# A hybrid decoder layer: the sample group's attention over its memory spread over the query pass, the attention and a two-pass output projection

## What was changed

- Query pass: the transposes of the sample queries and prompt keys are put behind single slabs, and VectorE scores the first 5 of the 16 key tiles there, a quarter of a tile behind each slab.
- Attention: 8 more key tiles are scored, one every two steps instead of one every step.
- Output projection: now two passes of 32 slabs (256 prompt tokens; then 256 prompt tokens and the 8 samples), the weight loaded twice. In the first pass the last 3 key tiles are scored, the samples' softmax is made (slabs 9 to 14), and the 16 value tiles are multiplied, two behind each of the slabs 15 to 22. The sum of squares moves from GpSimd to ScalarE and VectorE; the first half's norm is made and applied during the second pass.
- Three cache slots become a ring of six tiles for keys and values, and each large load is issued behind a given slab.

```diff
+        RING0 = XH + 2 * NC * GN[0] * 4
+        ring = [at(f"ring{k}", [P, D], F32, RING0 + k * D * 4) for k in range(4)]
+        assert XL <= RING0 and RING0 + 4 * D * 4 <= H0
         top[0] = H0
-        cache = more("cache", [P, 3, D])
+        ring += [more(f"ring{k}", [P, D]) for k in (4, 5)]
+        q_wide1 = more("q_wide1", [P, D])
...
-        g_o = Gemm("o", plain(i["xa_wo"], 2, 0), DB // 2, 2, SL, NC, x_high, x_low)
-
-        gemms = [g_wk, g_wv, g_lx, g_ly, g_qkv, g_z, g_bg, *g_out, *g_q, g_o]
+        O_GROUP = [1, 0]
+        g_o = [Gemm("o0", plain(i["xa_wo"], 2, 0), DB // 2, 2, SL, NC, x1_high, x1_low, tokens=slice(0, GN[1])),
...
+
+        SCORE0 = 10
+        SCORED = 5
+        LATE = 3
+        K_TURN0 = 18
+        VALUE0 = 15
+        VALUED = VALUE0 + B * MT // 2
+        WEIGH0 = 6
...
+            for t in range(3):
+                from_slab(g_q[0], 1 + 3 * t)
+                load_keys(t)
...
+            from_slab(g_q[1], 4)
+            load_query(0)
+            from_slab(g_q[1], 7)
+            load_prompt_keys(1)
+            pool.wait_ge(sem("x_mid"), 64)
+            pool.wait_ge(sem("norm_low"), 2 * NC)
+            from_slab(g_q[1], 10)
+            load_query(1)
+            for t in range(3, RN):
+                from_slab(g_q[1], 13 + 3 * (t - 3) + t // 5 * 3)
+                load_keys(t)
+                if t == 4:
+                    pool.wait_ge(sem("s_scored"), MT)
+                    load_query(2)
+            for t in range(RN, 2 * B * MT):
+                k = t - B * MT
+                b = (t - 3) // 2
+                if t == RN:
+                    from_slab(g_q[1], 25)
+                if t == RN + 1:
+                    from_slab(g_q[1], 28)
+                if t % 2 and t > RN + 1 and b < B:
+
                     pool.wait_ge(sem("s_scored"), (b - 1) * MT)
-                pool.dma_start(q_wide[b % 2], q_mid[b:b + 1, :].to_broadcast([P, D])).then_inc(sem(f"q_wide{b % 2}"), 16)
-                for c in range(MT):
-                    if b:
-                        pool.wait_ge(sem("s_scored"), (b - 1) * MT + c + 1)
-                        pool.dma_start(cache[:, c, :], i["cache_mem_k"][0, b, c * P:(c + 1) * P].rearrange("m h d -> m (h d)")).then_inc(sem(f"cache{c}"), 16)
-            for k in range(B * MT):
-                if k < 3:
-                    pool.wait_ge(sem("s_scored"), B * MT)
+                    load_query(b)
+                if k < 0:
+                    pool.wait_ge(sem("s_scored"), t - RN + 1)
+                    load_keys(t)
                 else:
-                    pool.wait_ge(*after("s_valued", k - 2))
-                pool.dma_start(cache[:, k % 3, :],
-                               i["cache_mem_v"][0, k // MT, k % MT * P:(k % MT + 1) * P].rearrange("m h d -> m (h d)")).then_inc(sem(f"values_in{k % 3}"), 16)
-            pool.wait_ge(*after("s_o_low", 1))
-            sum_squares(g_o, g_o.block0, xa_out)
+                    if k < RN:
+                        pool.wait_ge(sem("s_scored"), t - RN + 1)
+                    else:
+                        pool.wait_ge(*after("s_valued", k - RN + 1))
+                    load_values(k)
...
+                    query_row(3)
+                if K_TURN0 < p <= K_TURN0 + NC // 2:
+                    key_turned(p - K_TURN0 - 1)
...
+            for p in range(SLABS):
+                split_high(g_o[0], 0, p + SPLIT)
+                if p == 11:
+                    sample_exponentials()
+                if p == VALUED:
+                    sample_rows()
+                if p == VALUED + 2:
+                    sample_high()
+                if p % SL == SL - 1:
+                    take_o(0, p // SL)
+            for p in range(SLABS):
+                if p + SPLIT < SLABS:
+                    split_high(g_o[1], 0, p + SPLIT)
+                else:
+                    first_high(p + SPLIT - SLABS)
+                if p == 3:
+                    post_root(2)
+                if p == 8:
+                    act.wait_ge(sem("x_mid"), 64)
+                    act.wait_ge(sem("s_scored"), B * MT)
+                    load_x(0)
+                    load_x(1)
+                if p % SL == SL - 1:
+                    take_o(1, p // SL)
...
+                if SCORE0 <= p < SCORE0 + SCORED * XH_:
+                    sample_score((p - SCORE0) // XH_, (p - SCORE0) % XH_)
...
-            EARLY = 2
             for t in range(TT):
                 row_max(0, t)
                 if t:
                     normalize(0, t - 1)
             normalize(0, TT - 1)
-            for k in range(EARLY):
-                sample_scores(k)
             for h in range(XH_):
                 for t in range(TT):
                     if h + 1 < XH_:
                         row_max(h + 1, t)
-                    if h * TT + t + EARLY < B * MT:
-                        sample_scores(h * TT + t + EARLY)
+                    if t % 2:
+                        sample_scores(SCORED + (h * TT + t) // 2)
                     n = h * DC + t
                     dve.wait_ge(sem("pv_high"), n + 1)
-                    dve.tensor_tensor(x_low[:, n, 0:SEQ], ps[:, 6 + n % 2, :], x_high[:, n, 0:SEQ].bitcast(F32), ALU.subtract).then_inc(sem("pv_low"), 1)
+                    dve.tensor_tensor(x1_low[:, n], ps[:, 6 + n % 2, GROUP[1]], x1_high[:, n].bitcast(F32), ALU.subtract)
+                    dve.tensor_tensor(x0_low[:, n, 0:SEQ // 2], ps[:, 6 + n % 2, SEQ // 2:SEQ], x0_high[:, n, 0:SEQ // 2].bitcast(F32),
+                                      ALU.subtract).then_inc(sem("pv_low"), 1)
...
+            for p in range(SLABS):
+                split_low(g_o[0], 0, p + SPLIT)
+                for n in range(p * 3 // 2, (p + 1) * 3 // 2):
+                    if n < LATE * XH_:
+                        sample_score(B * MT - LATE + n // XH_, n % XH_)
+                if p == 10:
+                    sample_max()
+                if p == 12:
+                    sample_probs()
+                if p in (13, 14):
+                    sample_spread(p - 13)
+                if p == VALUED + 3:
+                    sample_low()
+                if p % SL == 0 and p:
+                    add_o(0, p // SL - 1)
+            for p in range(SLABS):
+                if p + SPLIT < SLABS:
+                    split_low(g_o[1], 0, p + SPLIT)
+                if p == 0:
+                    add_o(0, DB - 1)
+                if p == 2:
+                    post_mean(2)
+                if p == 4:
+                    post_rstd(2)
+                    dve.wait_ge(sem("acc_taken"), g_o[0].block0 + DB)
+                if p % SL == 0 and p:
+                    add_o(1, p // SL - 1)
+                if 0 <= p - WEIGH0 < NC:
+                    weigh_o(0, p - WEIGH0)
...
             def post_normed(kp):
 
                 for c in (2 * kp, 2 * kp + 1):
-                    w = NORM["norm_xa_post"] + c
-                    ins = dve.scalar_tensor_tensor(xa_out[:, c], xa_out[:, c], par[:, w:w + 1], ssum[:], ALU.mult, ALU.mult)
-                ins.then_inc(sem("xa_weighed"), 1)
-                dve.wait_ge(sem("xa_weighed"), kp + 1)
+                    weigh_o(1, c)
...
+                if p >= 9 and p % 8 == 1:
+                    query_turn(p // 8 - 1)
...
+                if p == 1:
+                    query_turn(3)
+                if K_TURN0 <= p < K_TURN0 + NC // 2:
+                    key_turn(p - K_TURN0)
...
-            for k in range(B * MT):
-                b, m = k // MT, k % MT
-                pe.wait_ge(sem(f"values_in{k % 3}"), 16 * (k // 3 + 1))
+
+            def sample_value(k):
+                b, m, t = k // MT, k % MT, B * MT + k
+                pe.wait_ge(sem(f"ring{t % RN}"), 16 * (t // RN + 1))
                 for h in range(XH_):
-                    ins = pe.matmul(ps[0:B, 4 + h, :], spread[:, m, b, h, :], cache[:, k % 3, h * DC * P:(h + 1) * DC * P],
+                    ins = pe.matmul(ps[0:B, 2 + h + h // 2 * 2, :], spread[:, m, b, h, :], ring[t % RN][:, h * DC * P:(h + 1) * DC * P],
                                     start=k == 0, stop=k == B * MT - 1)
                 ins.then_inc(sem("s_valued"), 1)
-            pe.wait_ge(*after("os_rows", 1))
-            for c in range(NC):
-                ins = pe.transpose(ps[:, 2, c * B:(c + 1) * B], os_rows[0:B, c * P:(c + 1) * P], ident[0:B, 0:B])
-            ins.then_inc(sem("os_turned"), 1)
-            pe.wait_ge(*after("s_o_low", 1))
-
-            gemm(g_o)
-            pe.wait_ge(sem("acc_taken"), g_o.block0 + DB - 1)
-            pe.wait_ge(sem("sq"), 3 * (DB - 1))
-            bank = g_o.acc(DB - 2) * 4
-            for k, v in enumerate((ssum[:], sq[:, 0], sq[:, 1])):
+
+            for p in range(SLABS):
+                slab(g_o[0], p, ready=(sem("pv_low"), KS * (p + 1)) if p < SL else None)
+                if p == 9:
+                    pe.wait_ge(sem("s_scored"), B * MT)
+                    for m in range(MT):
```

(184 more changed lines are left out.)

94 lines of the change are left out of this document (30 added, 64 removed).

## The computation

```python
def cross_attn(xn, mk, mv, p):
    B, L, _ = xn.shape
    q = (xn @ p['xa_wq']).reshape(B, L, XA_HEADS, XA_HEAD_DIM)      # 4 heads of 512
    s = jnp.einsum('blhd,bmhd->bhlm', q.astype(F32), mk.astype(F32)) * (XA_HEAD_DIM ** -0.5)
    pr = jax.nn.softmax(s, axis=-1)
    o = jnp.einsum('bhlm,bmhd->blhd', pr.astype(mv.dtype), mv).reshape(B, L, XA_WIDTH)
    return o @ p['xa_wo']

# in the layer, between the mixer and the SwiGLU
c = cross_attn(rmsnorm(x, p['norm_xa_pre']), mk, mv, p)
x = x + rmsnorm(c, p['norm_xa_post'])
f = swiglu(rmsnorm(x, p['norm_ffn_pre']), p)
```

## Baseline

| | |
|---|---|
| time, median of 3 | 3389.95 us (3389.52 to 3390.63) |
| the profiled execution's own time | 3392.68 us |
| its span in the trace | 3391.1 us |
| TensorE busy | 3197.7 us, 94% |
| VectorE busy | 1897.3 us, 56% |
| ScalarE busy | 1317.2 us, 39% |
| GpSimd busy | 195.6 us, 6% |
| mean granted clock of TensorE | 0.973 |
| DMA | 426.96 MB, mean 126 GB/s |

### One profiled run, no edit

How to read it: one execution, slowest core, us unless ns; L and a number is a source line. 1 busy time by engine, 2 the same in 40 slices (tenths; PEclk the granted TensorE clock), 3 DMA queues, 4 the chain that set the end, 5 groups by cost and what they waited for, 6 DMA issues and landing times.

```text
span 3391.1 us, 60586 instructions
## 1 busy us (share of the span) xinstructions
PE 3197.7 (94%) x24434; PEld 3024.4 (89%) x24434; DVE 1897.3 (56%) x2631; ACT 1317.2 (39%) x1920; POOL 195.6 (6%) x236
## 2 busy tenths in 40 slices
PE   7999999998799799998899689999999999999997
PEld 5789999997589799996299589999999999999997
DVE  4534234424766547746212788888888885322323
ACT  5433233325333445433022455555555554321222
POOL 0000000001231000001111000000000000000011
PEclk9999999999799999999999899999999999999999
DMA  7553333322200445767723333343333334432323
GB/s 257 170 186 93 87 93 93 92 82 66 70 6 1 141 159 186 227 210 273 267 85 101 116 112 117 112 121 118 118 118 112 121 118 142 142 113 93 100 94 126
DMA packets 434854, 426.96 MB, mean 126 GB/s; under 512 B 21499, under 2 KB 396556, under 8 KB 426719
## 3 DMA queue, kind: packets, MB, share of 16 engines
q1 hardware_dynamic: 419802, 345.07, 33.1%
q0 software_dynamic: 12352, 69.55, 5.8%
q10 hardware_dynamic: 2576, 10.62, 0.9%
HBM read 391.48 MB, written 33.95 MB: 125 GB/s over the span
## 4 chain that ended last, share of the span: by engine, by line
PE 81%; DVE 8%; issue 4%; DMA 3%; ACT 2%; POOL 2%; POOLq 0%; ACTq 0%; SPq 0%; DVEq 0%
PE ps L2292 21%; PE ps L2714 14%; PE ps L2543 9%; PE ps L2683 8%; PE ps L2685 8%; PE ps L2684 8%; PE ps L2289 4%; PE ps L2638 2%; DVE w_low L1489 1%; DMA cache<-in_cache_mem_k 1%; PE ps L2440 1%; ACT w_high L896 1%; PE ps L2471 1%; DVE cache L1991 1%; PE ps L2344 1%
## 5 line engine op out<-in xcount | busy, mean ns | idle before, releaser
L1489 DVE TENSOR_TENSOR w_low<-w_raw,w_high 128x1024 fp32r<-128x1024 f32 x324 | 396.6, 1225 | 751.4 <-ACT w_high L896 751.1
L2683 PE MATMUL ps<-set_high,w_hi 128*128 128x260 f32 x2464 | 701.5, 285 | 15.0 <-DVE set_low L2106 9.0
L2685 PE MATMUL ps<-set_high,w_lo 128*128 128x260 f32 x2464 | 699.2, 284 | 0.0
L2684 PE MATMUL ps<-set_low,w_hi 128*128 128x260 f32 x2464 | 699.2, 284 | 0.0
L896 ACT ACTIVATE w_high<-w_raw 128x1024 fp32r<-128x1024 f32 x324 | 343.0, 1060 | 715.7 <-PE ps L2292 375.6
L2683 PEld LDWEIGHTS ps<-set_high,w_hi 128*128 128x128 f32 x2464 | 467.0, 190 | 17.6 <-DVE set_low L2106 9.4
L2685 PEld LDWEIGHTS ps<-set_high,w_lo 128*128 128x128 f32 x2464 | 467.9, 190 | 0.0
L2684 PEld LDWEIGHTS ps<-set_low,w_hi 128*128 128x128 f32 x2464 | 466.6, 189 | 1.2 <-issue 1.2
L2292 PE MATMUL ps<-x_high,w_high 128*128 128x260 f32 x2080 | 418.4, 283 | 5.5 <-DVE w_low L1489 4.5
L2292 PE MATMUL ps<-x_low,w_high 128*128 128x260 f32 x2080 | 418.1, 283 | 0.0
L2292 PE MATMUL ps<-x_high,w_low 128*128 128x260 f32 x2080 | 417.2, 282 | 0.0
(11 more groups left out here) (477 smaller groups left out, 5602.9 us busy)
## 6 DMA issues: line engine op xcount, KB each, us to landing
w_raw<-in_w_in SPq DMA_DIRECT2D x96, 512.0 KB
raw<-in_ffn_w_up SPq DMA_DIRECT2D x176, 256.0 KB, 2.9
raw<-in_ffn_w_gate SPq DMA_DIRECT2D x176, 256.0 KB, 3.2
raw<-in_ffn_w_down SPq DMA_DIRECT2D x176, 256.0 KB, 2.9
w_raw<-in_w_out SPq DMA_DIRECT2D x64, 512.0 KB
w_raw<-in_xa_wq SPq DMA_DIRECT2D x64, 512.0 KB
w_raw<-in_xa_wk SPq DMA_DIRECT2D x32, 512.0 KB
w_raw<-in_xa_wv SPq DMA_DIRECT2D x32, 512.0 KB
```

Of the source, the lines that this page charges most:

```text
L1489: dve.tensor_tensor(w_low[:, slot], w_raw[:, (g.slab0 + jj) % RAW], w_high[:, slot].bitcast(F32), ALU.subtract).then_inc(sem("w_low_ready" ...
L2683: pe.matmul(ps[:, bank, 0:HALF], high, set_high[:, kp, x], start=kp == 0, stop=False)
L2684: pe.matmul(ps[:, bank, 0:HALF], high, set_low[:, kp, x], start=False, stop=False)
L2685: ins = pe.matmul(ps[:, bank, 0:HALF], low, set_high[:, kp, x], start=False, stop=kp == KP - 1)
```

## On the chip

About level: a run takes 0.24% less time than it did.

| | before | after |
|---|---|---|
| time, median | 3388.16 us (3383.13 to 3396.55) | 3380.63 us (3375.20 to 3386.97) |
| ratio of the times | | 0.9976, 95% interval 0.9968 to 0.9983 |
| span of the profiled execution | 3391.1 us | 3381.7 us |
| TensorE busy | 3197.7 us | 3200.7 us |
| VectorE busy | 1897.3 us | 1947.3 us |

The change makes the kernel faster by 0.24%, some 8 us, where 30 were forecast. Times are medians; what is read from a trace is of one profiled execution.

The account below looks back on a forecast made before the run. Between query pass and output projection TensorE was held not busy, the waits running through key loads and VectorE. 4 + 18 + 4 + 7 - 3 = 30 us off 3389.95 gives 3360 us, range 3343 to 3376.

Parts of the forecast that it names:

- transposes moved into the query pass: From 1539.6 to 1551.4 us only transposes and copies are made; inside the query pass they cost TensorE about their own time: 4 us off.
- the attention and the samples' softmax: Attention with samples' softmax falls from 92.9 to 75 us, 18 off; the 4 us behind the samples' value matmuls also go.
- the norm: Behind the projection: the 3.41 us reciprocal covers half the tokens, half the weighting's 11.4 us is done earlier; 7 us off.
- waits in the output passes: Output projection: 3 us added for waits on value tiles.
- the projection inside them: Output projection stays at 184.7 us, since its columns are the same in number.
- TensorE's own work: In the attention: score matmuls 30 us, value matmuls 28, transposes a few, about 62 us.
- The term for VectorE: In the attention, VectorE still hands over each step and keeps eight key tiles, so 75 us expected against about 62.
- The rival of the forecast: Value tiles at most 1 MB per 7.8 us; ten take 78 us in a 52 us stretch; about 3400 us; slower 0.04.

Follow-up runs that it names:

- the light scoring: Changed kernel with the eight key tiles of the attention scored over 8 of 512 columns a head, other products left out; 3370.57 us, ratio 0.9941 to the kernel before.

## Review

### Why the prediction was right in its direction and wrong in its size

The forecast was 3360 us (3343 to 3376), 30 us below the time before; measured were 3380.63, a ratio of 0.9976. It was a sum of four pieces: 4 us from transposes moved into the query pass, 22 from the attention and the samples' softmax, 7 from the norm, less 3 for waits in the output passes. In the traces the same four pieces are 4.9, 14.5 and 3.2 us saved, and 10.9 lost: 11.6 us in all instead of 30.

**The steps that failed.** Three terms had the wrong size. The attention was expected to take 75 us, and took 82.5. The output passes were to lose 3 us, and lost 10.9; the projection inside them was held to be unchanged, and was not, and the samples' softmax and transposes moved into them were put at nothing. The norm was to save 7 us, and saved 3.2. A fourth cost had no term at all: what the new key loads would meet at the end of the query pass, where they cost TensorE a wait of 10.8 us. That the transposes' term came out near its size in spite of this was luck.

**The main causes of the small gain are a pile of loads at the end of the query pass, VectorE's scoring in the attention, and what was added to the output passes.** With the late key loads held until the query pass was over, the kernel took 3371.91 us (ratio 0.9947), 8.7 us less than the changed one. With the eight key tiles of the attention scored over 8 of 512 columns, it took 3370.57 us (0.9941), 10.1 us less. With the samples' probabilities made one weight split earlier, and the last block squared before the next stage's split, it took 3376.11 us (0.9963), 4.5 us less. With all three it took 3358.57 us (0.9915). That this is nearly the 3360 us of the forecast is in part chance: its four pieces are 12.6, 24.3 and 3.7 us saved and 6.6 lost, where 4, 22, 7 and 3 were forecast, and most of the scoring in the attention is left out of it.

**The pile of loads.** The forecast looked for late tiles only in the output passes. GpSimd's queue, after the change (start us, us, instruction):

```profile
1528.12 1.05 POOL L690 DMA_DIRECT2D ring<-in_cache_mem_k  x2 [8.69 <-PE ps L2654]
1529.16 0.53 POOL L697 DMA_DIRECT2D q_wide<-q_mid  x1
1529.68 0.53 POOL L690 DMA_DIRECT2D ring<-in_cache_mem_k  x1
1536.89 0.53 POOL L690 DMA_DIRECT2D ring<-in_cache_mem_k  x1 [6.68 <-DVE s_scores L1988]
```

Four loads of 1 MB (three key tiles and a spread query row) go out within 2 us, a fifth follows. Only the first of them waits for a slab: from the ninth key tile on, the loads wait for a scored tile alone, and for all but the fifth that tile had been scored by then. From 1530 to 1547 us the queues moved (packets, MB, share of 16 engines):

```profile
GB/s 443 335 296 405 270 366 405 347 328 308 313 349 388 460 383 412 373 410 388 407 436 415 434 390 436 451 402 405 405 431 451 395 412 381 376 361 361 371 349 347
DMA packets 2027, 6.54 MB, mean 385 GB/s; under 512 B 124, under 2 KB 1386, under 8 KB 1386
...
q0 software_dynamic: 720, 5.24, 76.7%
q1 hardware_dynamic: 1306, 1.29, 22.5%
```

The engines were full (a mean share of 0.99). GpSimd's queue carried 5.24 MB in 720 packets (7.3 KB each) and had 76.7% of the time, the weights' queue 1.29 MB in 1306 packets (1 KB each). The Trainium skill, "DMA: Bandwidth & Descriptors", section "Queues, rings and completion order", states that each engine takes the queues in turn, a packet at a time. The two shares agree in direction, since the queue with the larger packets has the larger one; but the page counts several descriptors to a packet, and no run here shows whether the profile's packets are those, or changed their size.

The 512 KB slab of the output weight landed at 1547.1. No matmul needed it before the projection at 1632.6. But ScalarE and VectorE took their work in program order, and the split of that slab stood ahead of the scaling of the last query block (`q_t`), for which all scores wait: TensorE stood still for 10.8 us.

```profile
1547.14 1.06 ACT L923 ACTIVATE w_high<-w_raw 128x1024 fp32r<-128x1024 f32 x1 [9.53 <-DMA w_raw<-in_xa_wo]
...
1548.23 1.23 DVE L1548 TENSOR_TENSOR w_low<-w_raw,w_high 128x1024 fp32r<-128x1024 f32 x1 [9.36 <-ACT w_high L923]
1549.37 0.68 DVE L1978 TENSOR_TENSOR q_t<-ps,xsum 128x512 f32<-128x512 f32 x1
...
1550.11 6.18 PE L2716 MATMUL ps<-k_t,q_t 128*128 128x256 f32 x16 [10.78 <-DVE q_t L1978]
```

Two runs show the two links. With the scaling put ahead of the split, the slab as late as before, the wait was 0.8 us and the time 3372.87 us (ratio 0.9951). With the loads held and the order as it was, the slab was not late, the wait 3.1 us and the time 3371.91 us.

**What hid it.** The first stretch, up to the scores, came out at -4.9 us, near the forecast of -4, for other reasons. The kernel before had a pile of its own at the start of the same pass: two key tiles of 1 MB issued at 1441.2 us, and a weight slab that took until 1457.5. Its trace (the loads, the wait, and windows with the granted clock as the third figure from the end), with one window after the change:

```profile
1441.21 1.11 POOL L709 DMA_DIRECT2D cache<-in_cache_mem_k  x2 [0.30 <-POOL eye_b L705]
...
1440.93 16.56 DMA w_raw<-in_xa_wq
...
1459.88 0.58 PE L2543 MATMUL ps<-q_high,w_high 128*128 128x256 f32 x1 [6.30 <-DVE w_low L1489]
...
1450.00:1460.00 10.00, 3.69 (x31) 3.49 (x30) 1.64 (x3) 2.11 (x2) 0.00 (x0) 0.84 0.85 302
1460.00:1470.00 10.00, 10.00 (x70) 10.00 (x71) 5.76 (x5) 2.12 (x2) 0.00 (x0) 0.82 0.47 159
```

```profile
1450.00:1460.00 10.00, 10.00 (x86) 10.00 (x85) 6.57 (x7) 3.97 (x5) 1.65 (x3) 1.00 0.65 222
```

That wait of 6.3 us, and a clock of 0.82 behind it with 70 matmul instructions in 10 us instead of 86, are gone; these key loads are now tied to slabs. The change removed one late weight slab and made another. That the tie removed the old one was not tested by a run of its own.

**The attention.** TensorE's own work was put at 62 us, and the trace has it busy for 67.0 at a mean granted clock of 0.91. The stretch was put at 75, on the ground that VectorE had fewer tiles to score. It took 82.5. VectorE scores a tile every second step, 2.5 us in one piece, between taking one value product and the next, and TensorE has only two accumulators for these:

```profile
1572.54 0.69 DVE L1988 CUSTOM_DVE_ANT_0 ring<-ring,q_wide 128x512 f32<-128x512 f32 x1
...
1574.99 0.42 DVE L2074 TENSOR_TENSOR x_low<-ps,x_high 128x256 fp32r<-128x256 f32 x1
...
1575.80 1.98 PE L2738 MATMUL ps<-probs_t,kv_rows 128*128 128x512 f32 x4 [1.59 <-DVE x_low L2075]
```

A head's four value products took 9.1 us, and 7.22 with the light scoring; the stretch fell to 72.8 us. The term for VectorE was too small: it had to be read per step, not as a total.

Most of what the change did save here was not saved in the attention. In the kernel before (start us, us, what):

```profile
1637.20 2.00 PE ps L2616 x4
...
1701.13 1.88 ACT os_rows L1272
```

Between the last value product (1639.2) and the samples' value products (1644.3), and between these (1701.1) and the projection (1705.2), lay 9.2 us of the samples' softmax and transposes, which moved into the output passes. The attention itself went from 87.8 to 82.5 us. VectorE had waited 12.0 us in it for key loads and did not wait for them at all after the change, so less than half of that wait came back as time; no run here tests the link.

**The output passes.** 3 us were allowed, 10.9 came. Late tiles were the reason given, and it was wrong: TensorE waited 0.3 us for split weight slabs in the stage and for value tiles not measurably. The trace has 2.9 us for the samples' probabilities and 1.5 for slower matmuls behind that wait, 1.5 for eight slabs of 3.06 instead of 2.88 us between value products, 1.2 for 16 transposes, 1.1 for one more sum, and 2.2 for the second pass: its matmul instructions of 264 columns took 0.123 us each, those of 260 before the change and those of 256 in the first pass both 0.120. These come to 10.4 us. So the projection did not stay as it was, though its columns are the same in number. With the samples' probabilities made ahead of a split, the way from the first projection matmul to the norm's reciprocal fell from 258.0 to 253.6 us.

**The norm.** Forecast 7 us off, measured 3.2. The reciprocal did fall from 3.41 to 1.82 us and each step of the weighting from 1.35 to 0.82, but the reciprocal starts 5.7 us after the first sum where it took 4.3 before. ScalarE squared the last block only after it had split a tile of the next stage, for which TensorE waited 2.2 us. With that order turned round the wait went, and the 5.7 us stayed, since VectorE was then busy with a split of its own.

**The rival of the forecast**, value tiles too slow to come and a time of about 3400 us, did not happen. Two tiles take 6.96 us of TensorE, 0.435 us a matmul instruction, where the kernel before took 0.444, and TensorE shows no wait for one.

### What to carry to other kernels

When loads are moved ahead, list for each stretch of a few microseconds what is then in flight beside the next stage's small, urgent loads, and tie every one of the big ones, not most of them, to a step of the work. In an in-order engine, put what the next stage waits for ahead of preparation that has a load behind it. The first cure took 8.7 us off here, the second 7.8. What is moved out of one stage must be priced in the stage that takes it: 9.2 us of softmax and transposes left the attention, and the output passes grew by 10.9. And estimate a stage that two engines hand back and forth by the time of one step on each, with the longest uninterrupted piece of the slower one, not by the sums over the stage.

### What was not expected of the hardware

A queue with small packets fared badly beside one with large ones. One 512 KB slab took 16.7 us to land. From 1530 to 1547 us the weights, in packets of 1 KB, had 22.5% of the engines' time and moved 1.29 MB, GpSimd's queue, in packets of 7.3 KB, 76.7% and 5.24 MB.

An idle stretch cost more than its length. After the 10.8 us wait the granted clock was 0.57 in the ten microseconds of the gap and 0.74 in the next ten, and the first 16 score matmul instructions took 6.18 us. In the kernel before, where transposes ran just ahead of them and the granted clock was 1.00, they had taken 3.73. In the last head of the attention, behind a gap with a wait of 5.2 us, four value matmul instructions took 3.79 us at a granted clock of 0.50, in the heads before it 2.00 at a granted clock of 1.00: the two levels are 1.2 and 2.4 GHz. The Trainium skill, "TensorE: Matmul & The Clock Gate", section "What's actually happening", calls the halved clock the default state that activity releases; the traces agree, with 3.79 against 2.00 us for the same work.
